# Expert output rows formed in place of the gathered rows, and an eighth buffer for down weights

**Trace summary.** The page is one execution under the profiler, slowest core; times in us unless marked ns, Lnnn a source line. Parts: engine busy times, 40 slices in busy tenths (PEclk is TensorE's granted clock), DMA queues, the critical chain, the costliest instruction groups (busy, mean ns, idle before and its releaser), DMA issues. The chain is left out here.

```text
span 1171.0 us, 15355 instructions
## 1 busy us (share of the span) xinstructions
PE 1072.5 (92%) x5821; PEld 539.0 (46%) x5821; DVE 497.3 (42%) x1377; ACT 230.7 (20%) x515; POOL 196.6 (17%) x190
## 2 busy tenths in 40 slices
PE   8999999999999999986999999999999999889782
PEld 6874555655543333332543446544555433333230
DVE  3713686577741221111662414564777321112126
ACT  0311233321221000100511213343212100110003
POOL 0003000000011111100546633220000121111123
PEclk9999999999999999999999999999999999999995
DMA  8421120449489999997989988893976999999976
GB/s 302 150 86 70 69 82 2 153 192 420 182 330 420 420 420 420 420 421 300 389 323 387 391 315 351 309 400 151 378 321 261 357 410 418 421 420 420 421 327 231
DMA packets 86154, 358.82 MB, mean 306 GB/s; under 512 B 13991, under 2 KB 18220, under 8 KB 56380
## 3 DMA queue, kind: packets, MB, share of 16 engines
q1 hardware_dynamic: 64188, 279.57, 60.0%
q0 software_dynamic: 19808, 74.01, 16.1%
q10 hardware_dynamic: 2080, 4.19, 1.0%
HBM read 342.75 MB, written 31.16 MB: 319 GB/s over the span
## 5 line engine op out<-in xcount | busy, mean ns | idle before, releaser
L1983 PE MATMUL ahead_psum<-m_wg,top_xT 128*64 128x512 f32 x704 | 188.7, 596 | 7.3 <-DMA m_wg<-in_moe_w_gate_up 7.3
L2010 PE MATMUL n_psum_m<-m_wd,top_xT 128*64 128x512 f32 x456 | 122.7, 608 | 12.2 <-issue 9.9
L1983 PEld LDWEIGHTS ahead_psum<-m_wg,top_xT 128*64 128x64 f32 x704 | 59.2, 137 | 97.0 <-issue 83.6
L1450 PE MATMUL ahead_psum<-top_wide,top_xT 128*128 128x512 f32 x224 | 102.1, 599 | 1.5 <-PEq L159 1.5
L1983 PE MATMUL ahead_psum<-top_wide,top_xT 128*64 128x512 f32 x288 | 94.1, 595 | 2.2 <-DMA top_wide<-in_moe_w_gate_up 1.2
L1892 POOL DMA_INDIRECT expert_rows<-e_Y,m_dest x33 | 33.2, 1007 | 352.6 <-DVE e_Y L2062 295.7
L2457 PE MATMUL ahead_psum<-top_wide,top_xT 128*128 128x512 f32 x192 | 85.4, 596 | 0.3 <-ACT top_xT L2748 0.3
L2246 POOL DMA_INDIRECT cd_kv<-in_cache_kT,top_kpages x64 | 64.0, 1000 | 44.6 <-PE cd_psum_d L2500 26.0
L2053 DVE COPY top_xT<-n_psum_t 128x512 f32<-128x512 f32 x31 | 21.4, 692 | 115.0 <-PE n_psum_t L1966 115.0
L2010 PEld LDWEIGHTS n_psum_m<-m_wd,top_xT 128*64 128x64 f32 x456 | 38.9, 140 | 65.8 <-issue 63.2
L2106 DVE TENSOR_TENSOR top_xT<-top_xT,ahead_psum 128x256 f32<-128x256 f32 x31 | 13.0, 421 | 120.2 <-ACT top_xT L2076 120.2
(11 more groups left out here) (542 smaller groups left out, 1631.5 us busy)
## 6 DMA issues: line engine op xcount, KB each, us to landing
m_wg<-in_moe_w_gate_up SPq DMA_DIRECT2D x96, 1024.0 KB, 24.1
m_wd<-in_moe_w_down SPq DMA_DIRECT2D x54, 1024.0 KB, 24.4
top_wide<-in_moe_w_gate_up SPq DMA_DIRECT2D x32, 1024.0 KB, 21.0
cd_kv<-in_cache_kT SPq DMA_DIRECT2D x64, 256.0 KB
top_X<-in_moe_w_down SPq DMA_DIRECT2D x8, 1024.0 KB, 22.1
ab_w<-in_ab_w_in SPq DMA_DIRECT2D x2, 2048.0 KB, 11.6
top_wide<-in_ab_w_in SPq DMA_DIRECT2D x2, 2048.0 KB, 7.8
top_wide<-in_ab_w_out SPq DMA_DIRECT2D x2, 2048.0 KB, 8.8
```

The source lines that it names most:

```text
L1450: last = nc.tensor.matmul(half_bank(i, h)[:P, :], mixT[:, k, tok0(t):tok0(t) + P], w[h][:, k, :], start=(k == 0), stop=(k == KD - 1))
L1983: last = nc.tensor.matmul(pg[i % 2][64 * a:64 * a + 64, :], xgT[i % 2][:, j, 64 * a:64 * a + 64], wg[E.slot(i, a)][:, j * 512:(j + 1) * 51 ...
L2010: last = nc.tensor.matmul(py[n2][64 * a:64 * a + 64, :], hT[:, j, 64 * a:64 * a + 64], wd[E.slot(i, a)][:, j * D + n2 * 512:j * D + (n2 + ...
```

**Starting point.**

- time, median of 3 runs: 1172.88 us (1172.82 to 1174.65)
- profiled execution: its own time, its span: 1173.51 us, 1171.0 us
- TensorE busy (share of the span): 1072.5 us (92%)
- VectorE, ScalarE, GpSimd busy: 497.3, 230.7, 196.6 us
- moved by DMA: 358.82 MB, mean 306 GB/s
- one 1 MB weight load, issue to landing (median): 21.0 to 24.4 us

**Reference program.**

```python
def _hier_moe(x, w_coarse, b_coarse, w_fine, b_fine, w_gate_up, w_down):
    ...
    gates = (jax.nn.one_hot(top_i, EXP_PER_GROUP, dtype=jnp.float32) * w_top[..., None]).sum(axis=1)
    out = jnp.zeros_like(xt)
    for g in range(N_GROUPS):
        gate_g = jnp.where((grp == g)[:, None], gates, 0.0).astype(x.dtype)
        hg, hu = jnp.split(jnp.einsum('nd,edf->nef', xt, w_gate_up[g]), 2, axis=-1)
        out = out + jnp.einsum('nef,efd->nd', jax.nn.silu(hg) * hu * gate_g[..., None], w_down[g])
    return out.reshape(bsz, t, d)
...
    xp = _post_norm(xp, _hier_moe(xp, *moe), ln_g[l, 1], ln_b[l, 1])
```

**Modification.** VectorE writes the output row over the gathered row in xg, and the scatter reads it from there. The gather of four pairs later, into the same buffer, now waits for that scatter to land instead of for VectorE; VectorE no longer waits for a scatter. The room of Y becomes an eighth down buffer. So the down ring has eight buffers and the gate/up ring still has seven: after pair p the down loads 2p+8 and 2p+9 are issued, where before it was 2p+7 and 2p+8, and load 7 is issued once the router's tables are done. In the last pairs the written order changes: in the first layer the first column halves of down 30 and 31 come ahead of gate/up 31 and their second halves behind it; in the second layer down 30 and 31 come ahead of gate/up 31.

```diff
-    RING = 7
+    UP, DOWN = 7, 8
     def __init__(self, nc, A, M, l, X, wide):
         self.tokof = M.sb("tokof", [128, NPAIR], I32)
...
         self.extra = M.sb("extra", [1, 1], I32)
         self.half_at = M.sb("half_at", [128, 2, 2], I32)
         self.xg = [M.sb(f"xg{i}", [128, D]) for i in range(2)] + [X[:, i, :] for i in range(2)]
-        self.wg = [M.sb(f"wg{i}", [128, KD * 2 * DE]) for i in range(self.RING - 2)] + wide
-        self.wd = [M.sb(f"wd{i}", [128, 2 * D]) for i in range(self.RING - 1)] + [X[:, 2:4, :].rearrange("p t n -> p (t n)")]
+        self.wg = [M.sb(f"wg{i}", [128, KD * 2 * DE]) for i in range(self.UP - 2)] + wide
+        self.wd = [M.sb(f"wd{i}", [128, 2 * D]) for i in range(self.DOWN - 2)] + [X[:, 2:4, :].rearrange("p t n -> p (t n)")]
         self.w_out = [w[:, :].rearrange("p (k n) -> p k n", k=KD) for w in self.wg[-2:]]
         self.up_in = [[M.sem(f"up{h}_in{i}") for i in range(4)] for h in range(2)]
...
         self.w_dn = A["moe_w_down"].rearrange("l g e (p j) d -> (l g e p) (j d)", p=128)
         self.l = l
-    def slot(self, i, a):
+    def up_slot(self, i, a):
         if 2 * i + a < NE:
-            return (2 * i + a) % self.RING
+            return (2 * i + a) % self.UP
         return (((4, 0), (1, 2)), ((5, 6), (4, 0)))[self.l][(i - NE // 2) % 2][a]
-    def after(self, p):
-
-        return [n for n in (2 * p + self.RING, 2 * p + self.RING + 1) if n < NE]
+    def down_slot(self, i, a):
+
+        if 2 * i + a < NE:
+            return (2 * i + a) % self.DOWN
+        return ((2, 3), (0, 1))[(i - NE // 2) % 2][a]
+
+    def after(self, p, ring):
+
+        return [n for n in (2 * p + ring, 2 * p + ring + 1) if n < NE]
     def load_up(self, eng, n, halves=(0, 1)):
         for h in halves:
             part = slice(2048 * h, 2048 * h + 2048)
             row = (self.l * NE + n) * 128
-            eng.dma_start(self.wg[n % self.RING][:, part], self.w_gu[row:row + 128, part])\
+            eng.dma_start(self.wg[n % self.UP][:, part], self.w_gu[row:row + 128, part])\
                .then_inc(self.up_in[h][n // 2 % 4], 16)
     def load_down(self, eng, n):
         row = (self.l * NE + n) * 128
-        eng.dma_start(self.wd[n % self.RING][:, :], self.w_dn[row:row + 128, :]).then_inc(self.down_in[n // 2 % 4], 16)
+        eng.dma_start(self.wd[n % self.DOWN][:, :], self.w_dn[row:row + 128, :]).then_inc(self.down_in[n // 2 % 4], 16)
     def reload_up(self, eng, p, half_used, multiplied):
         for h, used in enumerate((half_used, multiplied)):
             eng.wait_ge(used, p + 1)
-            for n in self.after(p):
+            for n in self.after(p, self.UP):
                 self.load_up(eng, n, (h,))
     def reload_down(self, eng, p, projected):
         eng.wait_ge(projected, p + 1)
-        for n in self.after(p):
+        for n in self.after(p, self.DOWN):
             self.load_down(eng, n)
     def load_down_part(self, eng, n, half, landed):
         row = (self.l * NE + n) * 128
         cols = slice(512 * half, 512 * half + 512)
-        eng.dma_start(self.wd[n % self.RING][:, :].rearrange("p (j d) -> p j d", j=2)[:, :, cols],
+        eng.dma_start(self.wd[n % self.DOWN][:, :].rearrange("p (j d) -> p j d", j=2)[:, :, cols],
                       self.w_dn[row:row + 128, :].rearrange("p (j d) -> p j d", j=2)[:, :, cols]).then_inc(landed, 16)
     def fill(self, eng):
...
     x_in = [s.sem(f"x_in{i}") for i in range(5)]
     hot, tables, picked, rows_out = (s.sem(x) for x in ("hot", "tables", "picked", "rows_out"))
     xt, x0, sl, hr = first.turned, first.x0, first.sl, first.hr
+    first.tables = tables
     def sync(sp):
         def router():
...
     return (sync, gpsimd, tensor, vector, scalar), pt, pm, pr
-def expert_parts(nc, s, C, X, E, xT, xd, yd, first, px, py, unread, Y, y, y_in, lines, line_in, query):
+def expert_parts(nc, s, C, X, E, xT, xd, yd, first, px, py, unread, y, y_in, lines, line_in, query):
     main = NE // 2
...
     def gpsimd(pool):
         def rows(i):
             if i >= 4:
-                pool.wait_ge(yc, i - 3)
+                pool.wait_ge(ys[i % 2], 16 * ((i - 4) // 2 + 1))
             E.rows(pool, xd, i, xl[i % 4])
         def weights(i):
...
             if i == main:
                 for h, got in enumerate((wx[0], wx_second)):
                     for a in range(2):
-                        nc.gpsimd.indirect_dma_start(out=wg[E.slot(i, a)][:, 2048 * h:2048 * h + 2048], out_offset=None, in_=E.w_halves,
+                        nc.gpsimd.indirect_dma_start(out=wg[E.up_slot(i, a)][:, 2048 * h:2048 * h + 2048], out_offset=None, in_=E.w_halves,
                                                      in_offset=bass.IndirectOffsetOnAxis(ap=E.half_at[:, h, a:a + 1], axis=0))\
                             .then_inc(got, 16)
-            for dst, src, got in ((wg, E.w_gu, wx), (wd, E.w_dn, wxd))[i == main:]:
+            for dst, slot, src, got in ((wg, E.up_slot, E.w_gu, wx), (wd, E.down_slot, E.w_dn, wxd))[i == main:]:
                 for a in range(2):
                     at = 2 * (i - main) + a
-                    nc.gpsimd.indirect_dma_start(out=dst[E.slot(i, a)][:, :], out_offset=None, in_=src,
+                    nc.gpsimd.indirect_dma_start(out=dst[slot(i, a)][:, :], out_offset=None, in_=src,
                                                  in_offset=bass.IndirectOffsetOnAxis(ap=E.widx[:, at:at + 1], axis=0))\
                         .then_inc(got[i % 2], 16)
         def scatter(i):
             pool.wait_ge(yc, i + 1)
-            nc.gpsimd.indirect_dma_start(out=yd, in_=Y[i % 2][:, :], in_offset=None,
+            nc.gpsimd.indirect_dma_start(out=yd, in_=xg[i % 4][:, :], in_offset=None,
                                          out_offset=bass.IndirectOffsetOnAxis(ap=E.dest[:, i:i + 1], axis=0),
                                          bounds_check=2 * ROWS - 1, oob_is_err=False).then_inc(ys[i % 2], 16)
...
         pool.sem_inc(all_landed, 1)
     def sync(sp):
-        last = (NE - 1 - E.RING) // 2
+        last = (NE - 1 - E.UP) // 2
         for p in range(last - 1):
             E.reload_up(sp, p, gh, gu)
+            if p == 0:
+                sp.wait_ge(first.tables, 1)
+                E.load_down(sp, E.DOWN - 1)
             E.reload_down(sp, p, dn)
         E.reload_up(sp, last - 1, gh, gu)
-        E.reload_up(sp, last, gh, gu)
         if by_column_halves:
             sp.wait_ge(dn, last)
-            E.load_down(sp, NE - 3)
-            E.load_down_part(sp, NE - 2, 0, E.down_in[(main - 1) % 4])
-            sp.wait_ge(dn, last + 1)
-            E.load_down_part(sp, NE - 1, 0, E.down_in[(main - 1) % 4])
+            for n in (NE - 2, NE - 1):
+                E.load_down_part(sp, n, 0, E.down_in[(main - 1) % 4])
+            E.reload_up(sp, last, gh, gu)
             for n in (NE - 2, NE - 1):
                 E.load_down_part(sp, n, 1, down_second)
         else:
             E.reload_down(sp, last - 1, dn)
-            E.reload_down(sp, last, dn)
+            E.reload_up(sp, last, gh, gu)
         if lines:
             sp.dma_start(X[0:1, 4, :], lines[0].partition_broadcast(1)).then_inc(line_in, 16)
             sp.dma_start(xT[0:1, 4:8, 256:512], lines[1].rearrange("(o k n) -> o k n", o=1, k=4)).then_inc(line_in, 16)
...
             for j in range(4 * h, 4 * h + 4):
                 for a in range(2):
                     last = nc.tensor.matmul(pg[i % 2][64 * a:64 * a + 64, :], xgT[i % 2][:, j, 64 * a:64 * a + 64],
-                                            wg[E.slot(i, a)][:, j * 512:(j + 1) * 512],
+                                            wg[E.up_slot(i, a)][:, j * 512:(j + 1) * 512],
                                             start=(j == 0), stop=(j == KD - 1))
             last.then_inc((gh, gu)[h], 1)
...
                 for j in range(2):
                     for a in range(2):
                         last = nc.tensor.matmul(py[n2][64 * a:64 * a + 64, :], hT[:, j, 64 * a:64 * a + 64],
-                                                wd[E.slot(i, a)][:, j * D + n2 * 512:j * D + (n2 + 1) * 512],
+                                                wd[E.down_slot(i, a)][:, j * D + n2 * 512:j * D + (n2 + 1) * 512],
                                                 start=(j == 0), stop=(j == 1))
                 last.then_inc((dh, dn)[n2], 1)
...
         ins.then_inc(sem, 1)
     def copy_y(i, dve):
-        if i >= 2:
-            dve.wait_ge(ys[i % 2], 16 * (i // 2))
         for half, done in enumerate((dh, dn)):
             dve.wait_ge(done, i + 1)
-            part = slice(512 * half, 512 * half + 512)
-            last = nc.vector.scalar_tensor_tensor(out=Y[i % 2][:, part], in0=py[half][:, :], scalar=E.share[:, i:i + 1],
-                                                  in1=xg[i % 4][:, part], op0=ALU.mult, op1=ALU.add)
+            row = xg[i % 4][:, 512 * half:512 * half + 512]
```

(7 more changed lines are left out.)

**After the run.** The edit cost 0.98% of the run time.

| | before | after |
|---|---|---|
| time, median of 4 runs | 1173.77 us (1172.82 to 1176.93) | 1187.29 us (1184.34 to 1188.02) |
| ratio, 95% interval | | 1.0098 (1.0077 to 1.0120): slower, by about 1% |
| span of the profiled execution | 1171.0 us | 1185.1 us |
| mean granted TensorE clock | 0.982 | 0.976 |

The stretches of 12 us in which the weight stream had its hole before are filled now: the DMA engines are at 0.96 and 0.99 where they were at 0.81. (The columns are those of the earlier trace rows; the second layer runs 6.3 us later here, and its neighbours are shown.)

What follows compares the result with a forecast made beforehand. The weight stream, through gate/up 31's arrival, was taken to bound each layer's end: +2.7 us in the first and +5.2 us in the second make +7.9 us, of which 7 was taken, giving 1180.0 us, range 1172.5 to 1183.5.

Steps and rivals of the forecast that it cites:

- The weight stream sets the pace late in the layer: Late in each layer: DMA engines full at 1.02 and 424 GB/s; pair 15 waits 1.84 and 2.74 us for gate/up 31.
- A load waits for the bytes ahead of it on its queue: Last loads of each layer: each 1 MB of down loads ahead of gate/up 31 delays it by 2.5 us.
- The eighth buffer fills one hole of some 2.3 us in each layer: Stretches at 0.81 in each layer: down load 7 goes out early, moving the whole stream forward by at most 2.3 us.
- Net, gate/up 31 comes 2.7 us later in the first layer and 5.2 us later in the second, 7.9 us together: End of each layer: down loads ahead cost 5.0 and 7.5 us, less 2.3 us each, in sum +7.9 us.
- took off 0.9 us: Whole kernel: 7 us of the 7.9 us was taken, as some of the extra order may be hidden.
- the half product was taken to last as long as before: Pair 15's first gate/up half in each layer: only its start moves; the forecast sum has no term for its duration.
- Rows in place and later gathers are free: Output rows and gathers: rows in place change no duration, and the later gather is needed only three pairs on.
- The extra pair's weights still land in time: Second layer's end: extra weights, asked for when gate/up 31 has landed, have time to land behind pair 15's work.

**Why the prediction had the right cause and too small a price.**

The measured outcome: the change makes the kernel slower, 1.0098 of the time before (1.0077 to 1.0120), 1187.3 us against 1173.8 us. In each layer the last of the 16 pairs of experts, pair 15, begins with the product with the first half of its gate/up weights, called the half product below; it can start when the first half of the gate/up weights of expert 31 (gate/up 31, the last gate/up load of the layer) has landed. The main cause is not the rows formed in place and not the eighth buffer, but the order in which the changed kernel issues the last loads of each layer: gate/up 31 stands behind down loads that are not needed yet, it lands late, and TensorE's clock falls during the wait for it. With gate/up 31 issued ahead of the down loads 30 and 31 again in the changed kernel, and nothing else undone, the ratio to the kernel before is 1.0003 (0.9988 to 1.0018); with gate/up 31 put behind the down loads in the kernel before, and nothing else changed, it is 1.0137 (1.0109 to 1.0165).

- **The weight stream sets the pace late in the layer: right.** The prediction said that pair 15 starts when the first half of gate/up 31 lands. It still does: TensorE waited 4.64 us for it in the first layer and 7.12 us in the second, where it had waited 1.84 and 2.74 us.
- **A load waits for the bytes ahead of it on its queue: right.** The prediction priced 1 MB at 2.5 us, from the full rate of 424 GB/s. Putting 2 MB (first layer) and 3 MB (second layer) of down loads ahead of gate/up 31 in the kernel before, with nothing else changed, made the waits 5.28 and 7.46 us longer. The page "DMA: Bandwidth & Descriptors" of the Trainium skill, section "Queues, rings and completion order", says that each DMA engine consumes a row's descriptors in ring order; the two waits agree with that.
- **The eighth buffer fills one hole of some 2.3 us in each layer: right in size.** The hole lay in a stretch of 12 us early in each layer's experts, over which the DMA engines were busy 0.81 of the time; there they are now at 0.96 and 0.99. With the down loads 29 to 31 moved behind gate/up 31 and the eighth buffer kept, pair 15 started 1.84 and 2.68 us earlier, and the ratio was 0.9949 (0.9931 to 0.9968). So the buffer does bring something, and the changed kernel gives more than that away by the order.
- **Net, gate/up 31 comes 2.7 us later in the first layer and 5.2 us later in the second, 7.9 us together: right in the sum, in part by luck.** Pair 15 started 3.51 and 4.64 us later in its layer, 8.15 us together: 0.8 us more than forecast in the one layer and 0.6 us less in the other. The prediction then took off 0.9 us, in case something behind it hides a part. Nothing did: the first layer's half product ended 4.5 us later than before (541.15 against 536.64 us), and so did the layer's last product (553.21 against 548.70 us).
- **The step that failed: the half product was taken to last as long as before.** The prediction's sum moved the start of pair 15 and left every duration alone; it had no term for TensorE's clock and gave no reason for that. But behind the longer wait the half product took 6.09 us and 6.61 us and not 3.65: the granted clock fell within the wait (means of 0.80 and 0.70) and was 0.58 and 0.54 through the product. That is 2.44 + 2.96 = 5.4 us which stood in no term. That the standstill did it was shown by filling it: with products on constants that nobody reads put into the wait, and the loads as late as ever, the clock stayed at 1.00, the half products took 3.65 us, and the ratio went from 1.0098 (1.0077 to 1.0120) to 1.0050 (1.0033 to 1.0066). The page "TensorE: Matmul & The Clock Gate" of the Trainium skill, part 1, gives two states of the array's clock, 1.2 and 2.4 GHz, and describes a kernel in which waits for DMA drop it to the lower one. The trace agrees: the half products begin at 0.50, and 0.58 and 0.54 are the means over them.
- **The sum, mended:** 8.15 us of later start and 5.4 us of slower product are 13.55 us, of 1185.1 - 1171.0 = 14.1 us between the two profiled executions. The other 0.5 us is mostly what two shifts outside these spans leave: the first layer's first reload of gate/up weights came 1.44 us earlier than before (326.41 against 327.85 us), and from the first layer's last product to the second layer's first reload it took 1.8 us longer. Neither was traced to a cause. The same term added to the prediction's own 7.9 us gives 13.3 us, or 1186.2 us from 1172.88 us. The range ended at 1183.5 us, below every run of the changed kernel.
- **Rows in place and later gathers are free: right, as far as the runs tell.** VectorE's product-and-add took 751 ns (750 before). GpSimd now waits for its own scatters before it gathers, 52.2 and 33.4 us in all in the first layer, but the rows are used about three pairs later. With gate/up 31 ahead of down 30 and 31 again none of it shows in the time (ratio 1.0003). No run has the rows in place without the eighth buffer, so only the two together are shown to cost nothing. The waits of GpSimd in the first layer of the changed kernel (us in total, times, longest):

```profile
POOL top_X L1352 <- DMA expert_rows<-top_X,m_dest: 52.2, 6, 10.0
...
POOL m_xg L1352 <- DMA expert_rows<-m_xg,m_dest: 33.4, 4, 8.6
```

- **The extra pair's weights still land in time: right.** GpSimd asks for them at 1124.36 us in place of 1113.47 us, 4.6 us later in the layer, and the extra pair's product waits 1.30 us for VectorE and for no DMA:

```profile
1142.17 7.09 PE L1991 MATMUL ahead_psum<-top_wide,top_xT 128*64 128x512 f32 x32 [1.30 <-DVE top_xT L2061]
```

**What to carry to other kernels.**

When a full queue feeds a stage, a deeper buffer buys only the time in which the queue would have stood empty; what decided the end of the stage here is how many bytes stand ahead of the last load that is waited for, so order the queue by when each load is needed and not by when its buffer is free. When a change makes TensorE wait longer, price the wait and also the work behind it: here the clock's fall added 5.4 us to a start that came 8.15 us later. A cheap test of that second price is to put products that nobody reads into the wait.

**What was not expected of the hardware.**

The length of a wait did not decide alone whether the clock fell. Ahead of the half product of the second layer the kernel before waited 2.74 us, kept a clock of 1.00 and took 3.65 us; the changed kernel with gate/up 31 issued first again waited 2.73 us, the clock fell (0.89 in the wait, 0.72 in the product) and the product took 5.00 us.

```profile
1107.40:1110.10 2.70, 0.03 (x2) 0.00 (x0) 0.42 (x1) 0.38 (x1) 0.00 (x0) 1.00 1.06 428
1110.10:1113.80 3.70, 3.64 (x17) 1.11 (x17) 0.00 (x0) 0.00 (x0) 0.33 (x1) 1.00 1.01 418
...
1107.80:1110.50 2.70, 0.01 (x2) 0.00 (x0) 0.42 (x1) 0.38 (x1) 0.00 (x0) 0.89 1.03 417
1110.50:1115.50 5.00, 4.96 (x17) 1.44 (x17) 0.00 (x0) 0.00 (x0) 1.36 (x2) 0.72 0.99 410
```

The first two lines are of the kernel before, the last two of the changed kernel with gate/up 31 first again. Nor did every fall come with a standstill. In the kernel before, the first down product of the second layer, 16 matmul records that take 3.65 us elsewhere, took 4.68 us: the granted clock was 0.50 from 915 to 918 us, with TensorE busy all of that time and no idle time above 0.28 us in the 10 us ahead of it. What made it fall there was not examined.

```profile
916.12 4.68 PE L2010 MATMUL n_psum_m<-m_wd,top_xT 128*64 128x512 f32 x16
```
